# Sequence-state products turned round, and the recurrent group put in another order

## The chip, the cores and the metric

The kernel runs on one core of a Trainium2 chip. The metric is the device time of one execution in microseconds (us). The shown time before is the median of three runs.

## What is computed

A trunk of two layers over a prompt of 256 tokens and 8 sequences of 4 new tokens: SwiGLU, token mixing, SwiGLU. Token mixing holds attention and a recurrent part, the SSD scan, and the change lies in the scan alone. Cut to what matters:

```python
def ssd_scan(x, dt, a_head, bmat, cmat, h0):
    # h_t = exp(dt*A) h_{t-1} + dt * x_t B_t^T,  y_t = h_t C_t
    seg = a_cs[:, :, :, None] - a_cs[:, :, None, :]
    decay = exp(where(causal, seg, -inf))
    cb = einsum('bclgn,bcsgn->bclsg', cc, bc)
    y_diag = einsum('bclsgr,bcsgrp->bclgrp', cb[..., None] * decay, xdt)
    states = einsum('bclgn,bclgrp->bcgrpn', bc, xdt * to_end[..., None])
    h_last, h_prev = scan(step, h0, (states, chunk_decay))
    y_off = einsum('bclgn,bcgrpn->bclgrp', cc, h_prev) * exp(a_cs)[..., None]
    return y_diag + y_off, h_last
```

For the 8 sequences `h0` is an input (`state_ssm`), 8 x 32 heads x 64 x 128 numbers per layer, which is read, multiplied by `C` for `y_off`, advanced and written out.

## The kernel before, in words

Every engine has its own program, written out in order, and semaphores between them; nothing is reordered by a scheduler. The scan of a layer is a stage of 8 groups (4 heads each). A group `g` has two state tiles, `2g` and `2g+1`, each of 128 partitions (head and its 64 rows) by 8 sequences by 128; three buffers `h0` hold them. On each engine, in the order of the program:

- **PE** (TensorE), lines 2063 to 2138: after `y_read` of the group before, turns `x`, multiplies `B` by `C` (L2073), turns the fourfold copies `four` (L2076) and `B`; 8 steps of `fill`; the mid-state product (L2088); after `m_ready` the products with the decays (L2095, L2100), `h_mid` (L2104) and the end state (L2108, L2109), whose end raises `y_product`. Then for each of the two tiles: wait for the loaded state, turn its 8 sequences (L1807), `fill`, wait for ACT's copy `h0_t`, and 8 products, each with a sequence's 128x128 turned state as weights and 28 columns of `C` streaming past (L2127). Last the state update's products (L2135), which raise `state_product`, and 5 more fill steps.
- **fill** (L2045): the projections for the gates `z` and `g`, 24 tiles a layer in one PSUM bank, 8 steps each and 3 products a step (L1666 to L1668); 24 steps a group. ACT copies each finished tile out (`side`, L968 to L982; every other one of `z` ends with a Silu over the pair).
- **ACT** (ScalarE), lines 1001 to 1030: `b_tm`, `b_diag`, `h_mid`, `h_end`, the two copies `h0_t` (L1023), `side`, `decay_exps` of the next group (L987, Exp, with a table load when the last function was Silu), and `side_high`, the upper half `w_hi` of the next weight unit (L759). In an even group `side_high(3g+1)` stands between the two copies of `h0_t`, ahead of `decay_exps`.
- **DVE** (VectorE), lines 1442 to 1534: `xdt`, `xdte`, the product with `silu_z` (L1419), the decays times `cbm` (L1474, L1477, raising `m_ready`), the prompt's output (L1484 to L1493), `decays` of the next group (L1421), `side_low` (L1078, the lower half `w_lo`, which waits for ACT's `w_hi`), the samples' output (L1504 to L1510, raising `y_read`) and the new states (L1522, 16 instructions).
- **POOL** (GpSimd), lines 1637 to 1653: writes each new state tile out (L1647) when DVE has made it, and loads the tile three later into the same buffer (L1652) when that write has landed. So tile `2g+3` is asked for after the write of tile `2g`.
- **SP** (SyncE) loads the weight units `w_raw` and, after `seg_ready`, the decay sums of a later group.

Each layer has 12 weight units in the stage; the split of a unit into `w_hi` and `w_lo` must end before `fill` reaches it.

Of the kernel before, what the change touches and what calls it, by code (L numbers as in the profile page):

```python
# [19 lines left out]
ALU = mybir.AluOpType  # L20
# [98 lines left out]
def constants():  # L119
# [14 lines left out]
    pick = (i[:, None] % TS // NT == 2 * (i[:, None] // TS) + np.arange(2)[None]).astype(f)  # L134
# [55 lines left out]
def trunk(nc, x_prompt, x_sample, cache_kv_w128, cache_kv_w512, cache_kv_w2048, state_conv, state_ssm,  # L190
# [53 lines left out]
    pick = place("pick", [P, 2])  # L244
# [100 lines left out]
    dec = [r(f"dec{n}", [P, HPG, P]) for n in range(2)]  # L345
    four = r("four", [P, 3, 4, TS])
    dec_s = r("dec_s", [TS, HPG, TS])
# [4 lines left out]
    e_off = r("e_off", [P, 2, P])  # L352
# [11 lines left out]
    assert r.now <= R1 + 33024, r.now - R1  # L364
    y_sq = place("y_sq", [P, KI, T], at=R2 + 4 * 1152)
# [7 lines left out]
    with ExitStack() as ctx:  # L373
# [120 lines left out]
        h0_product = sem("h0_product", KI)  # L494
# [255 lines left out]
        def _(act):  # L750
# [83 lines left out]
            with act.Fori(0, DEPTH) as l:  # L834
# [152 lines left out]
                def decay_exps(g):  # L987

                    wait(act, seg_ready, l, g + 1)
                    for c in range(2):  # L990
                        last = act.activation(dec[c][:], dec[c][:], ACT.Exp)
                    last.then_inc(dec_ready.sem, 1)
                    act.activation(dec_s[:], dec_s[:], ACT.Exp)
                    wait(act, sums_in, l, 64 * (g + 1))
                    act.activation(e_off[:], e_sums[g % 2][:, :, 0:P], ACT.Exp)
# [78 lines left out]
        def _(dve):  # L1074
# [155 lines left out]
            with dve.Fori(0, DEPTH) as l:  # L1230
# [190 lines left out]
                def decays(g):  # L1421

                    if g == 0:
                        wait(dve, xbc_ready, l, XBC_UNITS)
                    else:
                        wait(dve, b_turned, l, g)
                    dve.tensor_copy(four[:, 0:2], flat[:, 2 * g:2 * g + 2, TP:T].unsqueeze(2).broadcast_to((P, 2, 4, TS)))
                    dve.tensor_copy(four[:, 2], flat[:, TILE_B + g, TP:T].unsqueeze(1).broadcast_to((P, 4, TS)))\
                        .then_inc(four_ready.sem, 1)
                    wait(dve, sums_in, l, 64 * (g + 1))  # L1430
                    for c in range(2):
                        for h in range(HPG):
                            dve.tensor_scalar(dec[c][:, h, :], sums[:, h, c, :],
                                              sums_tm[:, c, HPG * g + h:HPG * g + h + 1], 0.0,
                                              ALU.subtract, ALU.min)
                    for h in range(HPG):
                        last = dve.tensor_scalar(dec_s[:, h, :], sums_s[:, h, 0:TS],
# [8 lines left out]
                for g in range(G):  # L1446
# [37 lines left out]
                    dve.tensor_tensor(off_t[:], off, e_off[:], ALU.mult)  # L1484
# [10 lines left out]
                    if g % 2:  # L1495
                        side_low(3 * g)
# [725 lines left out]
```

## Time and profile before

| what | value |
|---|---|
| median of three runs | 2206.45 us (2205.55 to 2212.36) |
| profiled execution | 2209.1 us, its span 2207.5 us |
| PE busy, weight loads busy | 91%, 87% |
| DVE, ACT, POOL busy | 57%, 40%, 14% |
| granted TensorE clock, mean | 0.953 of full speed |
| scan stage, each layer | 198.6 us, from 542.9 to 741.5 and from 1614.7 to 1813.3 |

The two scan stages hold 18% of the span. PE's busy share is counted from pipelined instructions with modelled ends; how long a group takes is read from the time between the same instruction in two groups.

### The profile page before, as it was taken

How to read it: one execution, taken by the hardware profiler on the slowest of the kernel's cores; microseconds unless marked ns; L12 is line 12 of the kernel's file. 1: busy time of each engine (PE TensorE's matmuls, PEld its weight loads, DVE VectorE, ACT ScalarE, POOL GpSimd, SP SyncE). 2: the span in 40 equal slices, each digit the busy share in tenths (PEclk: the TensorE clock that was granted, in tenths of full speed). 3: DMA queues.
4: the chain of work that ended last, by engine and by line, in shares of the span. 5: the costliest groups of instructions: out<-in, count | busy, mean ns of one | idle time of the engine just before them, and what ended most of it. 6: DMA issues, size and time to landing. Idle time of an engine off the chain costs nothing.

```text
span 2207.5 us, 37873 instructions
## 1 busy us (share of the span) xinstructions
PE 2013.7 (91%) x14778; PEld 1925.5 (87%) x14778; DVE 1268.9 (57%) x2002; ACT 885.5 (40%) x1091; POOL 307.6 (14%) x160
## 2 busy tenths in 40 slices
PE   6999899997999888999989998998889988899996
PEld 5999898886888788999989998897878887899996
DVE  3664535776777472765366534547866766456633
ACT  3332343466444432433243234344744444243322
POOL 2000001211111265000000000012211115610000
PEclk9999998998999999999999999999989999999998
DMA  7554464343566333554444445454345652435442
GB/s 194 169 170 154 129 207 128 121 143 122 170 176 175 108 134 116 162 164 151 153 154 158 165 140 177 142 163 130 112 141 168 197 159 101 144 125 169 154 153 69
DMA packets 251422, 329.33 MB, mean 149 GB/s; under 512 B 12446, under 2 KB 222702, under 8 KB 251194
## 3 DMA queue, kind: packets, MB, share of 16 engines
q1 hardware_dynamic: 239000, 286.41, 41.1%
q0 software_dynamic: 11520, 40.36, 6.4%
q8 instruction: 80, 1.31, 0.2%
q10 hardware_dynamic: 776, 0.87, 0.1%
q14 instruction: 46, 0.38, 0.1%
HBM read 303.56 MB, written 26.41 MB: 149 GB/s over the span
## 4 chain that ended last, share of the span: by engine, by line
PE 68%; DVE 11%; issue 10%; ACT 3%; POOL 3%; DVEq 2%; DMA 2%; SPq 1%; POOLq 0%; ACTq 0%
PE ps L1666 19%; PE ps L1668 19%; PE ps L1667 19%; PE ps L1807 3%; POOL w_lo L1588 3%; DVE h L1522 2%; PE ps L2127 2%; ACT w_hi L759 2%; DVE w_lo L1078 1%; PE ps L1766 1%; PE ps L2095 1%; DVE dec L1474 1%; PE ps L2135 1%; DVE xdte L1462 1%; PE ps L2001 1%
## 5 line engine op out<-in xcount | busy, mean ns | idle before, releaser
L1666 PE MATMUL ps<-u_hi,w_hi 128*128 128x288 f32 x2736 | 835.4, 305 | 39.9 <-DVE u_lo L1126 13.2
L1667 PE MATMUL ps<-u_lo,w_hi 128*128 128x288 f32 x2736 | 819.5, 300 | 0.0
L1668 PE MATMUL ps<-u_hi,w_lo 128*128 128x288 f32 x2736 | 816.9, 299 | 0.0
L759 ACT ACTIVATE w_hi<-w_raw 128x2048 fp32r<-128x2048 f32 x237 | 453.7, 1914 | 752.1 <-PE ps L1668 733.0
L1078 DVE TENSOR_TENSOR w_lo<-w_raw,w_hi 128x2048 fp32r<-128x2048 f32 x188 | 430.3, 2289 | 373.7 <-ACT w_hi L759 373.6
L1666 PEld LDWEIGHTS ps<-u_hi,w_hi 128*128 128x128 f32 x2736 | 526.2, 192 | 52.1 <-issue 33.3
L1667 PEld LDWEIGHTS ps<-u_lo,w_hi 128*128 128x128 f32 x2736 | 527.0, 193 | 0.2
L1668 PEld LDWEIGHTS ps<-u_hi,w_lo 128*128 128x128 f32 x2736 | 526.9, 193 | 0.0
L1588 POOL TENSOR_TENSOR w_lo<-w_raw,w_hi 128x2048 fp32r<-128x2048 f32 x49 | 225.2, 4596 | 396.1 <-ACT w_hi L759 396.1
L1666 PE MATMUL ps<-h_hi,w_hi 128*128 (+1 forms) x704 | 210.2, 299 | 14.8 <-DVE w_lo L1078 14.8
L1667 PE MATMUL ps<-h_lo,w_hi 128*128 (+1 forms) x704 | 209.5, 298 | 0.0
L1668 PE MATMUL ps<-h_hi,w_lo 128*128 (+1 forms) x704 | 209.4, 297 | 0.0
L1666 PEld LDWEIGHTS ps<-h_hi,w_hi 128*128 128x128 f32 x704 | 134.0, 190 | 16.6 <-DVE w_lo L1078 10.7
L1668 PEld LDWEIGHTS ps<-h_hi,w_lo 128*128 128x128 f32 x704 | 134.2, 191 | 0.0
L1667 PEld LDWEIGHTS ps<-h_lo,w_hi 128*128 128x128 f32 x704 | 134.1, 191 | 0.0
L1624 POOL DMA_DIRECT2D out_dram<-kv_p x6 | 4.1, 681 | 843.2 <-DVE kv_s L1303 843.0
L1324 DVE SCALAR_TENSOR_TENSOR acc<-flat,conv_wt,acc 128x312 f32<-128x312 f32 x192 | 104.5, 586 | 7.3
L1666 PE MATMUL ps<-y_hi,w_hi 128*128 128x288 f32 (+1 forms) x256 | 79.4, 310 | 8.9 <-POOL w_lo L1588 8.9
L1162 DVE TENSOR_TENSOR b_normed<-ps,rinv 128x576 f32<-128x576 f32 x44 | 33.3, 757 | 85.7 <-PE ps L1668 85.7
L1667 PE MATMUL ps<-y_lo,w_hi 128*128 128x288 f32 (+1 forms) x256 | 77.7, 304 | 0.0
L1668 PE MATMUL ps<-y_hi,w_lo 128*128 128x288 f32 (+1 forms) x256 | 77.7, 304 | 0.0
L1522 DVE SCALAR_TENSOR_TENSOR h<-h,e_s,ps 128x128 f32<-128x128 f32 x256 | 69.0, 343 | 3.4
(296 smaller groups left out, 2440.6 us busy)
## 6 DMA issues: line engine op xcount, KB each, us to landing
w_raw<-in_ffn_w_dram SPq DMA_DIRECT2D x126, 1024.0 KB, 5.0
w_raw<-in_w_in_dram SPq DMA_DIRECT2D x82, 1024.0 KB, 5.3
out_dram<-h POOLq DMA_DIRECT2D x32, 512.0 KB, 4.2
w_raw<-in_w_ssd_out_dram SPq DMA_DIRECT2D x16, 1024.0 KB, 4.9
h<-in_state_ssm_dram POOLq DMA_DIRECT2D x26, 512.0 KB, 4.7
kv_in<-in_cache_kv_w_dram SPq DMA_DIRECT2D x32, 256.0 KB, 4.2
sums<-decay_sums SPq DMA_DIRECT2D x16, 512.0 KB, 3.9
w_raw<-in_w_o_dram SPq DMA_DIRECT2D x8, 1024.0 KB, 4.9
```

The source lines that it names most:

```text
L759: act.activation(w_hi[s][:], raw[s][:], ACT.Copy).then_inc(hi_ready[s].sem, 1)
L1078: dve.tensor_tensor(w_lo[s][:], raw[s][:], w_hi[s][:].bitcast(F32), ALU.subtract)\
L1162: dve.tensor_tensor(b_normed[:], ps[:, bank:bank + 2, 0:T], rinv_2, ALU.mult)\
L1324: last = dve.scalar_tensor_tensor(out=dst, in0=src, scalar=tap, in1=dst, op0=ALU.mult, op1=ALU.add)
L1462: dve.tensor_tensor(xdte[:, n, :].rearrange("p (h e) -> p h e", h=HPG), xdt[:, c, :].rearrange("p (h e) -> p h e", h=HPG), to_end[:, n, he ...
L1522: last = dve.scalar_tensor_tensor(out=h0[tile % 3][:, b, :], in0=h0[tile % 3][:, b, :], scalar=e_s[g % 2][:, t, TS + b:TS + b + 1], in1=ps ...
L1588: pool.tensor_tensor(w_lo[s][:], raw[s][:], w_hi[s][:].bitcast(F32), ALU.subtract)\
L1666: pe.matmul(out, wh, hi, start=first, stop=False)
L1667: pe.matmul(out, wh, lo, start=False, stop=False)
L1668: return pe.matmul(out, wl, hi, start=False, stop=last)
L1807: return pe.transpose(out, src, square[0:p, 0, 0:p])
L2127: last = pe.matmul(ps[:, 3, at:at + OFF_W], h0_t[:, b, :], fc[:, TP + b * NT:TP + b * NT + OFF_W], start=True, stop=True)
```

## The change

Three things are changed.

1. **The product with the sequence states.** The turned state (128 x 256 x 4) is now what streams, and the 32 columns of `C` are the weights: four products of 256 columns, each in its own 32 output partitions, in one bank (`state_rows`). This forms every token with every sequence; ACT copies the bank to `r_rows` (128x512), and four products with a constant 0/1 matrix in `pick` (now 128x66, before 128x2) take out each token's own sequence.
2. **The order of the group.** On PE the first state is turned before the mid-state product and the second right after it, both ahead of the decay products; the fill steps are cut 4, 4, 4, 4 and 8. On DVE `decays` of the next group moves ahead of the prompt's output. On ACT the copies `four` come over from DVE, and `decay_exps` now stands ahead of `side_high(3g+1)`.
3. **Two sets** of `dec`, `dec_s` and `e_off`, for even and odd groups, in the space of `conv_out`; so ACT (group 0) and DVE (group 1's decays) wait for the write of `conv_out`.

The diff, cut to its core:

```diff
-    pick = (i[:, None] % TS // NT == 2 * (i[:, None] // TS) + np.arange(2)[None]).astype(f)
+    pick = np.zeros((P, 2 + 2 * TS), f)
+    pick[:, 0:2] = i[:, None] % TS // NT == 2 * (i[:, None] // TS) + np.arange(2)[None]
+    for half in range(2):
+        own = (i[:, None] % TS == j[None]) & (j[None] // NT == 4 * half + i[:, None] // TS)
+        pick[:, 2 + half * TS:2 + half * TS + TS] = own
...
+                def copies_of_four(g):
+
+                    if g == 0:
+                        wait(act, xbc_ready, l, XBC_UNITS)
+                    act.activation(four[:, 0:2], flat[:, 2 * g:2 * g + 2, TP:T].unsqueeze(2)
+                                   .broadcast_to((P, 2, 4, TS)), ACT.Copy)
+                    act.activation(four[:, 2], flat[:, TILE_B + g, TP:T].unsqueeze(1).broadcast_to((P, 4, TS)),
+                                   ACT.Copy).then_inc(four_ready.sem, 1)
...
+                    turned_state(2 * g)
                     if g and g % 2 == 0:
                         side_high(3 * g - 1)
                     side(3 * g)
                     wait(act, h_mid_product, l, g + 1)
                     act.activation(h_mid[:], ps[:, 7, 0:256], ACT.Copy).then_inc(h_mid_ready.sem, 1)
+                    turned_state(2 * g + 1)
                     if g % 2:
                         side_high(3 * g)
...
-                    for t in range(2):
-                        wait(act, h0_turned, l, 2 * g + t + 1)
-                        act.activation(h0_t[:], ps[:, 4:6, :].rearrange("p k (b c) -> p (k b) c", c=P), ACT.Copy)\
-                            .then_inc(h0_t_ready.sem, 1)
-                        if t and g + 1 < G:
-                            decay_exps(g + 1)
-                        side(3 * g + 1 + t)
-                        if t == 0 and g % 2 == 0:
-                            side_high(3 * g + 1)
+                    if g == 0:
+                        wait(act, conv_done_out, l, 32)
+                    wait(act, r_product, l, g + 1)
+                    act.activation(r_rows[:], ps[:, 6, :].rearrange("p (t c) -> p t c", t=2), ACT.Copy)\
+                        .then_inc(r_ready.sem, 1)
+                    side(3 * g + 1)
+                    if g + 1 < G:
+                        copies_of_four(g + 1)
+                        decay_exps(g + 1)
+                    if g % 2 == 0:
+                        side_high(3 * g + 1)
+                    side(3 * g + 2)
...
                         .then_inc(m_ready.sem, 1)
+                    if g + 1 < G:
+                        decays(g + 1)
                     if g and g % 2 == 0:
                         side_low(3 * g - 1)
+                    if g % 2:
+                        side_low(3 * g)
 
                     wait(dve, y_product, l, g + 1)
...
-                    if g % 2:
-                        side_low(3 * g)
-                    if g + 1 < G:
-                        decays(g + 1)
                     if g % 2 == 0:
                         side_low(3 * g + 1)
 
-                    wait(dve, h0_product, l, 2 * g + 2)
+                    wait(dve, h0_product, l, g + 1)
...
-                    filled = fill(filled, 8)
+                    filled = fill(filled, 4)
+
+                    def turn_state(tile):
+
+                        if tile < 3:
+                            wait(pe, h0_in[tile], l, 16)
+                        else:
+                            wait(pe, h0_later[tile % 3], l, 16 * (tile // 3))
+                        for b in range(NB):
+                            last = turn(ps[:, 4 + b // 4, (b % 4) * P:(b % 4 + 1) * P], h0[tile % 3][:, b, :])
+                        last.then_inc(h0_turned.sem, 1)
+
+                    def state_rows(t):
+
+                        wait(pe, h0_t_ready, l, 2 * g + t + 1)
+                        of_part = h0_t[:].rearrange("p (f j) c -> p j f c", j=4)
+                        for j in range(4):
+                            last = pe.matmul(ps[TS * j:TS * j + TS, 6, t * 256:(t + 1) * 256], fc[:, TP:T], of_part[:, j],
+                                             start=True, stop=True)
+                        return last
+
+                    if g:
+                        wait(pe, state_read, l, 4 * g - 1)
+                    turn_state(2 * g)
+                    filled = fill(filled, 4)
 
                     wait(pe, xdt_ready, l, g + 1)
                     wait(pe, b_ready, l, g + 1)
                     pe.matmul(ps[:, 7, 0:256], b_tm[:, 0, :], xdte[:, 0, :], start=True, stop=True)\
                         .then_inc(h_mid_product.sem, 1)
+                    if g:
+                        wait(pe, state_read, l, 4 * g)
+                    state_rows(0)
+                    turn_state(2 * g + 1)
+                    filled = fill(filled, 4)
+
                     wait(pe, m_ready, l, g + 1)
...
                     last.then_inc(y_product.sem, 1)
-
-                    if g:
-                        wait(pe, state_read, l, 4 * g)
+                    state_rows(1).then_inc(r_product.sem, 1)
+                    filled = fill(filled, 4)
+
+                    wait(pe, r_ready, l, g + 1)
                     for t in range(2):
...
-                        for b in range(NB):
-                            at = 384 + t * TS + b * NT
-                            last = pe.matmul(ps[:, 3, at:at + OFF_W], h0_t[:, b, :],
-                                             fc[:, TP + b * NT:TP + b * NT + OFF_W], start=True, stop=True)
-                        last.then_inc(h0_product.sem, 1)
+                        out = ps[:, 3, 384 + t * TS:384 + (t + 1) * TS]
+                        for f in range(2):
+                            last = pe.matmul(out, r_rows[:, t, f * P:(f + 1) * P], pick[:, 2 + f * TS:2 + (f + 1) * TS],
+                                             start=f == 0, stop=f == 1)
+                    last.then_inc(h0_product.sem, 1)
...
                     last.then_inc(state_product.sem, 1)
-                    filled = fill(filled, 5)
+                    filled = fill(filled, 8)
```

Where instructions now stand. First ACT in an even group (group 2), from the copy `h_end` on; `w_hi` is the weight half made by `side_high(3g+1)`, `dec`, `e_off` and `e_s` are the next group's Exps. Before:

```order
L1019 ACTIVATE h_end<-ps 128x256 [waits h_end_out]
L1023 ACTIVATE h_t<-ps 128x1024 [waits h0_turned]
L979 ACTIVATE silu_z<-ps 128x288 [waits unit_done1]
L982 ACTIVATE silu_z<-silu_z 128x576
L759 ACTIVATE w_hi_52<-w_raw_50 128x2048 [waits unit_done1,raw_in1]
L1023 ACTIVATE h_t<-ps 128x1024 [waits h0_turned]
L991 ACT_TABLE_LOAD
L991 ACTIVATE dec_152<-dec_152 128x512 [waits seg_ready]
```

And now:

```order
L1049 ACTIVATE h_end<-ps 128x256 [waits h_end_out]
L1054 ACTIVATE r_rows<-ps 128x512 [waits r_product]
L991 ACTIVATE silu_z<-ps 128x288 [waits unit_done1]
L994 ACTIVATE silu_z<-silu_z 128x576
L1016 ACTIVATE four<-flat 128x256
L1018 ACTIVATE four<-flat 128x128
L1003 ACT_TABLE_LOAD
L1003 ACTIVATE dec_odd_172<-dec_odd_172 128x512 [waits seg_ready]
L1003 ACTIVATE dec_odd_173<-dec_odd_173 128x512
L1005 ACTIVATE dec_s_odd<-dec_s_odd 32x128
```

The two copies `h_t` have left this place, and the copies `four`, the table load and the Exps have moved ahead of `w_hi`, which follows four rows further on, after `e_off` and `e_s`.

Then DVE in the same group, from the last of the prompt's output to the samples' output; `w_lo` is `side_low(3g+1)`. Before:

```order
L1493 SCALAR_TENSOR_TENSOR flat<-flat,skip,off_t 128x128
L1427 COPY four<-flat 128x256 [waits b_turned]
L1428 COPY four<-flat 128x128
L527 REGISTER_ALU
L1433 TENSOR_SCALAR dec_152<-sums,sums_tm 128x128 [waits sums_in]
L1433 TENSOR_SCALAR dec_152<-sums,sums_tm 128x128 x3
L1433 TENSOR_SCALAR dec_153<-sums,sums_tm 128x128 x4
L1437 TENSOR_SCALAR dec_s<-sums_s,sums_tm 32x32 x4
L1078 TENSOR_TENSOR w_lo_54<-w_raw_50,w_hi_52 128x2048 [waits hi_ready1]
L1504 TENSOR_TENSOR off_s<-ps,e_s_168 128x64 [waits h0_product]
```

And now:

```order
L1527 SCALAR_TENSOR_TENSOR flat<-flat,skip,off_t 128x128
L1111 TENSOR_TENSOR w_lo_54<-w_raw_50,w_hi_52 128x2048 [waits hi_ready1]
L1534 TENSOR_TENSOR off_s<-ps,e_s_168 128x64 [waits h0_product]
L1536 TENSOR_TENSOR off_s<-off_s,ps 128x64
L1540 SCALAR_TENSOR_TENSOR flat<-flat,skip,off_s 128x32 x2
```

The decays have left this place for an earlier one, and `w_lo`, with its wait for ACT's `w_hi`, still stands ahead of the samples' output.

Last PE in the same group, around the turn of the second state (`h_2_146`, loaded by POOL, semaphore `h0_later2`). Before, 20 rows and more behind the decay products L2095:

```order
L2127 MATMUL ps<-flat,h_t 128x28 [waits h0_t_ready]
L2127 MATMUL ps<-flat,h_t 128x28 x7
L1807 MATMUL ps<-square,h_2_146 128x128 [waits h0_later2]
L1807 MATMUL ps<-square,h_2_146 128x128 x7
L527 REGISTER_ALU
```

And now, ahead of them (L2155):

```order
L2142 MATMUL ps<-xdte,b_tm 128x256 [waits b_ready,xdt_ready]
L539 REGISTER_ALU [waits state_read]
L2131 MATMUL ps<-h_t,flat 32x256 [waits h0_t_ready]
L2131 MATMUL ps<-h_t,flat 32x256 x3
L1837 MATMUL ps<-square,h_2_146 128x128 [waits h0_later2]
L1837 MATMUL ps<-square,h_2_146 128x128 x7
```

The wait for the second state's load has moved from behind `y_product` to a place between the mid-state product and the decay products.

## Rows read from the trace of the kernel before

**Rows 1.** The page: the chain that ended last, shares of the span by engine.
```profile
PE 68%; DVE 11%; issue 10%; ACT 3%; POOL 3%; DVEq 2%; DMA 2%; SPq 1%; POOLq 0%; ACTq 0%
```

**Rows 2.** Windows: stretch, length, busy PE PEld DVE ACT POOL, clock, DMA share, GB/s.
```profile
542.90:564.50 21.60, 19.52 (x175) 18.13 (x175) 12.01 (x38) 14.18 (x25) 1.82 (x3) 1.00 0.61 170
736.40:741.50 5.10, 2.22 (x16) 2.00 (x16) 4.31 (x16) 2.81 (x4) 0.90 (x1) 1.00 0.04 12
542.90:741.50 198.60, 179.47 (x1513) 166.57 (x1513) 139.01 (x428) 91.37 (x158) 31.84 (x38) 0.97 0.60 172
1614.70:1813.30 198.60, 179.39 (x1512) 166.49 (x1512) 139.00 (x428) 91.42 (x158) 31.89 (x38) 0.97 0.60 172
```

**Rows 3.** Timeline of DVE, groups 4 and 5: start, length, engine, line, out<-in, [idle before].
```profile
653.93 0.43 DVE L1484 TENSOR_TENSOR off_t<-ps,e_off 128x256 f32<-128x256 f32 x1 [0.87 <-PE ps L2109]
...
661.01 2.29 DVE L1078 TENSOR_TENSOR w_lo<-w_raw,w_hi 128x2048 fp32r<-128x2048 f32 x1 [2.46 <-ACT w_hi L759]
663.94 0.23 DVE L1504 TENSOR_TENSOR off_s<-ps,e_s 128x64 f32<-128x64 f32 x1 [0.65 <-PE ps L2127]
...
665.05 4.43 DVE L1522 SCALAR_TENSOR_TENSOR h<-h,e_s,ps 128x128 f32<-128x128 f32 x16
...
677.90 0.42 DVE L1484 TENSOR_TENSOR off_t<-ps,e_off 128x256 f32<-128x256 f32 x1 [3.07 <-PE ps L2109]
...
688.77 1.38 DVE L1522 SCALAR_TENSOR_TENSOR h<-h,e_s,ps 128x128 f32<-128x128 f32 x5
```

**Rows 4.** Timeline of POOL, groups 2 and 5, and the landing times of its 26 state loads.
```profile
592.16 0.91 POOL L1647 DMA_DIRECT2D out_dram<-h  x1 [12.48 <-DVEq L1534]
...
596.77 0.89 POOL L1652 DMA_DIRECT2D h<-in_state_ssm_dram  x1 [2.06 <-DMA out_dram<-h]
...
668.46 0.91 POOL L1647 DMA_DIRECT2D out_dram<-h  x1 [12.67 <-DVEq L1534]
...
674.11 0.89 POOL L1652 DMA_DIRECT2D h<-in_state_ssm_dram  x1 [3.03 <-DMA out_dram<-h]
...
DMA to landing us min/median/max: 4.5/4.7/5.9
```

**Rows 5.** Timeline of PE, group 5, and the value products of the samples' attention.
```profile
674.88 1.09 PE L2095 MATMUL ps<-dec,xdt 128*64 128x128 f32 x16 [1.36 <-DVE dec_s L1477]
...
677.70 1.04 PE L1807 MATMUL ps<-square,h 128*128 128x128 f32 x8
678.49 0.38 PE L1666 MATMUL ps<-u_hi,w_hi 128*128 128x288 f32 x1
...
681.76 1.86 PE L2127 MATMUL ps<-flat,h_t 128*128 128x28 f32 x16
...
435.89 1.85 PE L1987 MATMUL ps<-kv_in,p_wide 128*32 128x256 f32 x28
```

**Rows 6.** Timeline of ACT, group 4, from `h_end` on.
```profile
654.01 0.38 ACT L1019 ACTIVATE h_end<-ps 128x256 f32<-128x256 f32 x1 [3.76 <-PE ps L2109]
...
658.49 0.68 ACT L982 ACTIVATE silu_z<-silu_z 128x576 f32<-128x576 f32 x1
659.08 1.90 ACT L759 ACTIVATE w_hi<-w_raw 128x2048 fp32r<-128x2048 f32 x1
...
661.90 1.28 ACT L991 ACT_TABLE_LOAD   x1
663.20 1.15 ACT L991 ACTIVATE dec<-dec 128x512 f32<-128x512 f32 x2
...
664.76 0.25 ACT L998 ACTIVATE e_s<-e_sums 128x80 f32<-128x80 f32 x1
```

**Rows 7.** Windows around two idle stretches of PE; columns as in Rows 2.
```profile
738.40:741.40 3.00, 0.18 (x2) 0.00 (x0) 2.37 (x9) 2.71 (x4) 0.90 (x1) 1.00 0.03 10
741.40:744.90 3.50, 3.44 (x15) 3.44 (x16) 2.00 (x1) 1.47 (x1) 0.89 (x1) 0.56 0.93 273
1835.30:1841.70 6.40, 3.82 (x28) 3.48 (x27) 3.71 (x1) 2.18 (x1) 0.00 (x0) 1.00 0.24 82
```

More of the change, by code:

```diff
@@ L243, in trunk @@
     small = place("small", [TS, 6 * TS + NB])
-    pick = place("pick", [P, 2])
+    pick = place("pick", [P, 2 + 2 * TS])
     ident, ones, tri, sgt = (square[:, n, :] for n in range(4))
@@ L344, in trunk @@
     r = Plan(R1 + 33024)
-    dec = [r(f"dec{n}", [P, HPG, P]) for n in range(2)]
+    dec = [[r(f"dec{n}", [P, HPG, P]) for n in range(2)]]
     four = r("four", [P, 3, 4, TS])
-    dec_s = r("dec_s", [TS, HPG, TS])
+    dec_s = [r("dec_s", [TS, HPG, TS])]
     assert r.now <= R2
@@ L364, in trunk @@
     assert r.now <= R1 + 33024, r.now - R1
+    r = Plan(R1)
+    r_rows = r("r_rows", [P, 2, 2 * P])
+    dec.append([r(f"dec_odd{n}", [P, HPG, P]) for n in range(2)])
+    dec_s.append(r("dec_s_odd", [TS, HPG, TS]))
+    e_off.append(r("e_off_odd", [P, 2, P]))
+    assert r.now <= R1 + 16384
     y_sq = place("y_sq", [P, KI, T], at=R2 + 4 * 1152)
@@ L990, in decay_exps @@
                     for c in range(2):
-                        last = act.activation(dec[c][:], dec[c][:], ACT.Exp)
+                        last = act.activation(dec[g % 2][c][:], dec[g % 2][c][:], ACT.Exp)
                     last.then_inc(dec_ready.sem, 1)
-                    act.activation(dec_s[:], dec_s[:], ACT.Exp)
+                    act.activation(dec_s[g % 2][:], dec_s[g % 2][:], ACT.Exp)
                     wait(act, sums_in, l, 64 * (g + 1))
-                    act.activation(e_off[:], e_sums[g % 2][:, :, 0:P], ACT.Exp)
+                    act.activation(e_off[g % 2][:], e_sums[g % 2][:, :, 0:P], ACT.Exp)
                     if g >= 2:
@@ L998, in decay_exps, with turned_state @@
                     act.activation(e_s[g % 2][:], e_sums[g % 2][:, :, P:], ACT.Exp).then_inc(e_ready.sem, 1)
+                def copies_of_four(g):
[5 more added lines that the diff above has]
+                                   ACT.Copy).then_inc(four_ready.sem, 1)
+                def turned_state(tile):
+                    wait(act, h0_turned, l, tile + 1)
+                    act.activation(h0_t[:], ps[:, 4:6, :].rearrange("p j (b c) -> p (j b) c", b=4), ACT.Copy)\
+                        .then_inc(h0_t_ready.sem, 1)
                 wait(act, kv_out, l, 16 * 6)
+                copies_of_four(0)
                 decay_exps(0)
@@ L1421, in decays @@
                 def decays(g):
[L1423 to L1429, printed above, removed]
+                    if g == 1:
+                        wait(dve, conv_done_out, l, 32)
                     wait(dve, sums_in, l, 64 * (g + 1))
@@ L1436, in decays @@
                     for h in range(HPG):
-                        last = dve.tensor_scalar(dec_s[:, h, :], sums_s[:, h, 0:TS],
+                        last = dve.tensor_scalar(dec_s[g % 2][:, h, :], sums_s[:, h, 0:TS],
                                                  sums_tm[0:TS, 2, HPG * g + h:HPG * g + h + 1], 0.0,
@@ L2094, in _ @@
                             at = c * 256 + (h // 2) * P
-                            pe.matmul(ps[half, 0, at:at + P], xdt[:, c, h * HD:(h + 1) * HD], dec[c][:, h, :],
+                            pe.matmul(ps[half, 0, at:at + P], xdt[:, c, h * HD:(h + 1) * HD], dec[g % 2][c][:, h, :],
                                       start=True, stop=True)
@@ L2099, in _ @@
                         at = 320 + (h // 2) * TS
-                        pe.matmul(ps[half, 3, at:at + TS], xdt_s[0:TS, h * HD:(h + 1) * HD], dec_s[:, h, :], start=True,
-                                  stop=True)
+                        pe.matmul(ps[half, 3, at:at + TS], xdt_s[0:TS, h * HD:(h + 1) * HD], dec_s[g % 2][:, h, :],
+                                  start=True, stop=True)
                     wait(pe, h_mid_ready, l, g + 1)
@@ L2110, in _ @@
                     last.then_inc(y_product.sem, 1)
-                    if g:
-                        wait(pe, state_read, l, 4 * g)
+                    state_rows(1).then_inc(r_product.sem, 1)
+                    filled = fill(filled, 4)
+                    wait(pe, r_ready, l, g + 1)
                     for t in range(2):
-                        tile = 2 * g + t
-                        if tile < 3:
-                            wait(pe, h0_in[tile], l, 16)
-                        else:
-                            wait(pe, h0_later[tile % 3], l, 16 * (tile // 3))
-                        for b in range(NB):
-                            last = turn(ps[:, 4 + b // 4, (b % 4) * P:(b % 4 + 1) * P], h0[tile % 3][:, b, :])
-                        last.then_inc(h0_turned.sem, 1)
-                        filled = fill(filled, 3 if t else 8)
-                        wait(pe, h0_t_ready, l, tile + 1)
-                        for b in range(NB):
-                            at = 384 + t * TS + b * NT
-                            last = pe.matmul(ps[:, 3, at:at + OFF_W], h0_t[:, b, :],
-                                             fc[:, TP + b * NT:TP + b * NT + OFF_W], start=True, stop=True)
-                        last.then_inc(h0_product.sem, 1)
+                        out = ps[:, 3, 384 + t * TS:384 + (t + 1) * TS]
[3 more added lines that the diff above has]
+                    last.then_inc(h0_product.sem, 1)
                     wait(pe, h_end_ready, l, g + 1)
```

16 lines of the change are left out of this document (10 added, 6 removed).

## The prediction

> **What bounds the kernel now.** I read the page's chain first: PE holds 68% of what ended last [rows 1]. That is the whole program, and the change touches only the scan stage, so next come windows over the two stages: 198.6 us in each layer, at a mean clock of 0.97 [rows 2]. What bounds a group there is read from the timelines, by two points. **V** is where DVE begins the new states (L1522); just before it, it has raised `y_read`, for which PE's next group waits. **Y** is where DVE begins the prompt's output (L1484), released by PE's last product of the end state. In even group 4 Y is 653.93 and V 665.05; then odd group 5 has Y at 677.90 and V at 688.77 [rows 3]. So even Y to V takes 11.1 us, odd 10.9, and V to the next Y 12.9: 47.7 us for a pair. In Y to V stand the two turned states, ACT's copies and the 28-column products, one after the other on PE. In the even one DVE meanwhile waits 2.46 us for ACT's `w_hi`, splits the weight unit until 663.3, and waits 0.65 us more for PE [rows 3]: the split is nearly as late as PE's products.
>
> **The products.** Removed are 16 fp32 products of 28 columns a group; the trace shows two records for each, and 16 records take 1.86 us [rows 5], so 3.7 us of PE a group. `state_rows` is not in the trace; nearest is L1987, also 256 columns into strips of 32 output partitions: 28 records in 1.85 us, or, less the last one's 0.4, 0.05 us each [rows 5]. Its 8 records a tile cost 0.5 us. At the other end, strips that don't overlap: 8 turns of 128 columns go in 0.79 us [rows 5], so 0.2 a record at 256 columns and 1.6 us a tile. I take 0.5, by the row of the same shape. The 8 records that pick rows load 128 columns of weights as L2127's do: 0.9 us. PE is left with 1.8 us a group less. Had PE's work been the bound, that would be 29 us over 16 groups. But two orders now bind.
>
> **The second state's load, V to Y.** It was turned behind Y, and is now turned ahead of the decay products, without which there is no Y. Its load begins only when an older tile has been made and written. From V to the write's issue are 3.4 us (665.05 to 668.46), from there to the load's issue 4.6 and 5.65 us, 5.1 in the mean, and the landing takes 4.7 [rows 3, 4]: V + 13.2. PE is there sooner. Before, it went from V to the decay products in 9.8 us (665.05 to 674.88), with 13 fill steps and its waits for DVE [rows 3, 5]; now up to the second turn there are 3 steps more (0.4 each, by 8 from 678.49 to 681.76), a turn of 0.8 and 0.5 of `state_rows`, less the 1.36 us wait that now comes later: 11 us after an odd group. After an even one the 8 steps at the group's end lie ahead of V, and it is some 8. So PE waits 2 to 5 us, then needs 0.8 for the turn, 1.65 for 4 steps and 3.0 from the decay products to Y (674.88 to 677.90) [rows 3, 5]. V to Y: 13.2 + 0.8 + 1.65 + 3.0 = 18.7 us against 12.9, in 7 of a layer's 8 groups.
>
> **The odd group, Y to V.** `state_rows` 0.5, 4 steps 1.65, the picks 0.9, then DVE's output 1.1 (663.94 to 665.05 [rows 3]) and 0.1 of signals: 4.3 us against 10.9. ACT's `h_end` (0.38) and `r_rows` (128x512, between that and the Silu's 0.68 [rows 6]; I take 0.6) fit beside the 4 steps.
>
> **The even group, Y to V.** DVE's order is: prompt's output, `w_lo`, samples' output. `w_lo` waits for `w_hi`, and ACT now does the copies of `four` and the Exps first. ACT's chain: the fill tile is complete at Y + 2.15; copy and drain 0.5, Silu 0.6 (658.49 to 659.08): Y + 3.25. `four` is one 128x256 copy of 0.4 and one of half the size, 0.55 together; table load 1.3, Exps 1.8 (663.20 to 665.01), `w_hi` 1.9: Y + 8.8. DVE adds `w_lo` 2.3 and the output 1.1: V is Y + 12.2, against 11.1 [rows 3, 6]. PE's 8 steps at the end are over by Y + 7.3, and it stands 5 us waiting for `y_read`. So what was removed on PE lies under that wait. A quoted price would change the sum here: the Trainium skill, ScalarE: Activation LUTs, section What ACT_TABLE_LOAD costs, gives about 2.7 us for a switch. By that the sum would be 14 us higher (five loads in the chains of a layer, 1.4 us each, two layers); the row's 1.28 us decides.
>
> **Group 0.** Before, V came 21.6 us after the start [rows 2]; an even chain of 11.1 and one table load more (1.3) put Y at 9.2. Now PE does 4 more steps, two turns and `state_rows` ahead of Y, 3.8 us, and waits for the first state, asked for as the stage begins: PE is there after 3.4 us, the landing takes 4.5 to 5.9 [rows 4], so 1 to 2.5; I take 2. Y is 15.0, V 15.0 + 12.2 + 1.3 = 28.5.
>
> **At nothing:** the copies and decays that leave DVE's middle (2.8 us stood beside its wait for `w_hi`, and stay beside PE's load wait); the second set of decays, since PE is at the load when they are ready; the waits for `conv_out`, whose write starts with the stage, 20 us before ACT's `r_rows`; `pick`, 34 KB once instead of 1 KB.
>
> **The sum.** A layer: 28.5 + 4 odd groups of (18.7 + 4.3) + 3 even ones of (18.7 + 12.2) + the 5.1 of the end [rows 2] = 218.3 us against 198.6: +19.7, or +39.4 in two. To that comes the clock. In two idle stretches of 3 us, the clock stood at 0.56 for 3.5 us after one, and did not fall after the other [rows 7]. A fall so costs 1.5 us of PE. The waits of 5 us at `y_read` are followed by slack at the load. The wait at the load in an odd group, the longer one, is followed by Y's chain; I count one fall in each, 4 x 1.5 x 2 = 12 us, and leave those of even groups to the range. Total +51.4. The profiled execution took 2209.1, its span 2207.5, and lies 2.65 above the median; against the median the forecast is 2206.45 + 51.4 = **2258 us**.
>
> **The rivals.**
> 1. *The clock falls at every load wait*, 7 a layer: 21 us instead of 12, 2267 us. The row at 738 speaks for it, the one at 1835 against [rows 7]. The Trainium skill, TensorE: Matmul & The Clock Gate, section HAM oscillation, describes just this, a wait for data in each turn of a loop that throttles the next each time; the trace agrees in one of two rows. Chance 0.18.
> 2. *Strips that do not overlap*: 1.1 us behind Y in every group, +18: 2276 us. L1987 speaks against it [rows 5]. Chance 0.06.
> 3. *The loads are not late*, because POOL's write and load go quicker than 13.2 us. V to Y would be 11 or 8 + 5.45, that is 16.4 and 13.5 (I take 14.5, since PE may wait for `xdte` there); a layer is 28.5 + 4 x 18.8 + 3 x 28.6 + 5.1 = 194.6, two together 8 us less: 2198 us, faster. It decides below some 9 to 11 us from V to landing; the shortest that the rows allow is 3.4 + 4.6 + 4.5 = 12.5 [rows 3, 4]. Chance 0.05.
> 4. *The weight split is out of the chain* (the change does not put ACT's `w_hi` behind the Exps in effect, because ACT reaches it early): all 8 groups go as odd ones, 15.0 + 4.3 + 7 x 23.0 + 5.1 = 185.4, 26 us less: 2180 us. It needs ACT ready before Y + 2, where the order has 5.6 us of work ahead of `w_hi`. Chance 0.04.
>
> **How the numbers follow.** The forecast has the remaining 0.67. Low end: no falls, 39.4, and each load 0.7 us quicker as in rival 3's shortest, 14 x 0.7: +30, and some 4 us for a first state that is in time: 2232; I go to 2230. High end: rivals 1 and 2 give 2267 and 2276, both together 2285. So 2230 to 2285 leaves out the two faster rivals and some of the tails. About 0.3% (6.6 us) is what a measurement of this kernel tells from no change. Faster 0.09 (rivals 3 and 4), same 0.03 (a partly late load with no falls), slower 0.88.
>
> **What would show it.** In the changed kernel: the turn of the second state idle until a load lands some 13 us behind V; in even groups DVE's `w_lo` idle for 5 us or more behind `w_hi` with the Exps ahead of it on ACT, and PE idle for `y_read`; `state_rows` 8 records in 0.5 us; pairs of 54 us instead of 47.7; stages near 225 us. I am wrong if even groups show DVE's samples' output released by PE, or the second turn without a wait.

## The result and the profile after

The changed kernel takes 2267.4 us in the median against 2206.0 for the kernel before, timed with it, a ratio of 1.027 [1.025, 1.028]: 61 us slower. The forecast was 2258, slower, in a range of 2230 to 2285. The profiled execution took 2268.2 us with a span of 2266.6, 59.1 above the span before; the working below is against the spans. Of the executions timed for the next section, a single one of four_buffers took 4790.3 us, for a reason that is not known; its row is without it. Line numbers are now some 30 higher: V is L1552, Y is L1518.

The page's chain, to be held against [rows 1]:

```profile
PE 64%; issue 11%; DVE 7%; DMA 7%; ACT 4%; POOL 3%; DVEq 3%; SPq 1%; POOLq 0%; ACTq 0%
```

PE's share fell and DMA's rose from 2 to 7%: transfers now stand in the chain. The two scan stages, from the first turn to 5.1 us behind the last V (columns as in [rows 2]):

```profile
540.17:772.45 232.28, 185.86 (x1449) 165.36 (x1449) 138.17 (x414) 98.67 (x180) 34.25 (x38) 0.86 0.50 147
1642.28:1871.60 229.32, 184.34 (x1449) 163.94 (x1449) 138.09 (x414) 98.67 (x180) 34.25 (x38) 0.87 0.51 149
```

They were 198.6 us at a clock of 0.97. PE has 64 records fewer and is busy for longer, at a lower clock. Now one pair of groups, 2 and 3, on DVE:

```profile
611.79 0.42 DVE L1518 TENSOR_TENSOR off_t<-ps,e_off 128x256 f32<-128x256 f32 x1 [5.20 <-PE ps L2169]
...
620.78 2.29 DVE L1111 TENSOR_TENSOR w_lo<-w_raw,w_hi 128x2048 fp32r<-128x2048 f32 x1 [6.87 <-ACT w_hi L771]
622.99 0.22 DVE L1534 TENSOR_TENSOR off_s<-ps,e_s 128x64 f32<-128x64 f32 x1
...
623.91 4.42 DVE L1552 SCALAR_TENSOR_TENSOR h<-h,e_s,ps 128x128 f32<-128x128 f32 x16
...
645.50 0.42 DVE L1518 TENSOR_TENSOR off_t<-ps,e_off_odd 128x256 f32<-128x256 f32 x1 [1.27 <-PE ps L2169]
...
648.67 0.22 DVE L1534 TENSOR_TENSOR off_s<-ps,e_s 128x64 f32<-128x64 f32 x1 [1.04 <-PE ps L2178]
...
649.78 1.38 DVE L1552 SCALAR_TENSOR_TENSOR h<-h,e_s,ps 128x128 f32<-128x128 f32 x5
```

Even Y to V is 12.1 us, with 6.9 of idle time before `w_lo` (2.46 before, [rows 3]); `off_s` then follows without a wait, so PE's products are long done. V to Y is 21.6, odd Y to V 4.3. What `w_lo` waits for is on ACT, in the same group:

```profile
615.22 0.40 ACT L1016 ACTIVATE four<-flat 128x256 f32<-128x256 f32 x1
615.52 0.29 ACT L1018 ACTIVATE four<-flat 128x128 f32<-128x128 f32 x1
615.83 1.28 ACT L1003 ACT_TABLE_LOAD   x1
617.13 1.16 ACT L1003 ACTIVATE dec_odd<-dec_odd 128x512 f32<-128x512 f32 x2
...
618.85 1.89 ACT L771 ACTIVATE w_hi<-w_raw 128x2048 fp32r<-128x2048 f32 x1
```

`w_hi` starts 3.6 us after `four` does: copies, table load and Exps. PE in the same pair, fill steps left out:

```profile
624.05 1.11 PE L1837 MATMUL ps<-square,flat 128*128 128x128 f32 x4 [4.67 <-DVE flat L1540]
...
632.91 0.64 PE L2131 MATMUL ps<-h_t,flat 128*32 128x256 f32 x8
637.08 1.97 PE L1837 MATMUL ps<-square,h 128*128 128x128 f32 x8 [3.53 <-DMA h<-in_state_ssm_dram]
...
641.86 1.72 PE L2155 MATMUL ps<-dec_odd,xdt 128*64 128x128 f32 x16
```

PE stands 4.67 us for `y_read`, then 3.53 for the second state. The eight turns behind that wait take 1.97 us instead of 1.04, the decay products 1.72 instead of 1.09 [rows 5]. POOL's write and load, and the clock over the same time:

```profile
627.31 0.91 POOL L1677 DMA_DIRECT2D out_dram<-h  x1 [13.66 <-DVEq L1564]
...
632.08 0.90 POOL L1682 DMA_DIRECT2D h<-in_state_ssm_dram  x1 [2.15 <-DMA out_dram<-h]
```

```profile
619.10:624.00 4.90, 0.28 (x3) 0.04 (x1) 3.07 (x6) 1.94 (x2) 0.00 (x0) 0.87 0.00 0
624.00:629.30 5.30, 5.25 (x24) 4.97 (x25) 4.98 (x19) 0.96 (x4) 1.17 (x2) 0.50 0.74 229
629.30:633.50 4.20, 4.20 (x35) 3.43 (x34) 4.12 (x12) 1.82 (x3) 1.52 (x2) 0.97 0.74 217
633.50:637.00 3.50, 0.05 (x4) 0.00 (x0) 2.62 (x13) 0.00 (x0) 1.32 (x1) 0.91 0.80 204
637.00:642.30 5.30, 5.22 (x24) 4.95 (x26) 0.36 (x1) 2.82 (x2) 0.00 (x0) 0.50 0.66 199
```

V to the write's issue is 3.4 us, from there to the load's 4.8, and PE goes on 5.0 later: V + 13.2, the forecast to a tenth; that the last two terms, 5.1 and 4.7 in the forecast, are off by 0.3 either way and cancel is luck. But both waits are followed by 5.3 us at 0.50, the 1.2 GHz level. Each such fall costs 2.65 us of PE, where 1.5 was taken. Step by step, us:

| step | forecast | layer 0 | layer 1 |
|---|---|---|---|
| start to V, group 0 | 28.5 | 26.3 | 26.3 |
| odd Y to V | 4.3 | 4.3 | 4.3 |
| even Y to V | 12.2 | 12.1 | 12.1 |
| V to Y, mean of 7 | 18.7, and falls of 12 in all | 21.1 | 20.6 |
| stage | 218.3, and the falls | 232.3 | 229.3 |

### The profile page after: what moved, and what is told of

Same layout as the page of the kernel before. It is cut to its first block, busy times and chain, and to the rows that moved or that the text cites. A ratio compares the mean times of both kernels' runs of the same rounds, so it can differ in the third digit from the quotient of the medians.

```text
span 2266.6 us, 37633 instructions
## 1 busy us (share of the span) xinstructions
PE 2020.0 (89%) x14650; PEld 1917.5 (85%) x14650; DVE 1269.3 (56%) x1970; ACT 901.8 (40%) x1139; POOL 313.1 (14%) x160
## 4 chain that ended last, share of the span: by engine, by line
PE 64%; issue 11%; DVE 7%; DMA 7%; ACT 4%; POOL 3%; DVEq 3%; SPq 1%; POOLq 0%; ACTq 0%
PE ps L1696 19%; PE ps L1698 18%; PE ps L1697 18%; DMA h<-in_state_ssm_dram 3%; POOL w_lo L1618 3%; PE ps L1837 3%; DMA out_dram<-h 3%; DVE w_lo L1111 2%; ACT w_hi L771 2%; DVEq L1564 1%; PE ps L1796 1%; PE ps L2155 1%; PE ps L2048 1%; DMA w_raw<-in_ffn_w_dram 1%; DVE h L1552 1%
## 5 line engine op out<-in xcount | busy, mean ns | idle before, releaser
L1696 PE MATMUL ps<-u_hi,w_hi 128*128 128x288 f32 x2736 | 846.4, 309 | 37.9 <-DVE u_lo L1159 13.4
L1697 PE MATMUL ps<-u_lo,w_hi 128*128 128x288 f32 x2736 | 827.8, 303 | 0.0
L1696 PEld LDWEIGHTS ps<-u_hi,w_hi 128*128 128x128 f32 x2736 | 534.6, 195 | 56.9 <-issue 38.0
L1697 PEld LDWEIGHTS ps<-u_lo,w_hi 128*128 128x128 f32 x2736 | 534.8, 195 | 0.2
L1698 PEld LDWEIGHTS ps<-u_hi,w_lo 128*128 128x128 f32 x2736 | 534.9, 196 | 0.0
L1696 PE MATMUL ps<-h_hi,w_hi 128*128 (+1 forms) x704 | 210.1, 298 | 14.8 <-DVE w_lo L1111 14.8
L1837 PE MATMUL ps<-square,h 128*128 128x128 f32 x256 | 44.5, 331 | 47.7 <-DMA h<-in_state_ssm_dram 47.7
L1837 PEld LDWEIGHTS ps<-square,h 128*128 128x128 f32 x256 | 36.8, 170 | 55.5 <-DMA h<-in_state_ssm_dram 54.4
```

Source lines behind the costliest of these rows:

```text
L1696: pe.matmul(out, wh, hi, start=first, stop=False)
L1697: pe.matmul(out, wh, lo, start=False, stop=False)
L1698: return pe.matmul(out, wl, hi, start=False, stop=last)
L1837: return pe.transpose(out, src, square[0:p, 0, 0:p])
```

## The experiments

Three theories were set against each other. **A**: the two orders cost, by the load ahead of Y and the Exps ahead of `w_hi`, and the clock falls in the waits; the products are a gain that lies under them. **B**: the new products cost (strips, the hop over ACT). **C**: the clock is the whole loss. Ratios are against the kernel before, timed on the same chip; from the first to the last of these twelve kernels its median was 2208.6 to 2209.1 us. The changed kernel stands in comparisons with its 2267.4 us from above.

| kernel | median us | ratio [interval] | expected by A |
|---|---|---|---|
| products_alone | 2215.7 | 1.0036 [1.0018, 1.0053] | 2203 |
| order_alone | 2284.7 | 1.0364 [1.0343, 1.0384] | 2259 |
| w_hi_early | 2240.0 | 1.0158 [1.0141, 1.0175] | 2239 |
| w_lo_late | 2222.3 | 1.0065 [1.0046, 1.0085] | 2205 |
| keep_busy | 2242.8 | 1.0153 [1.0128, 1.0177] | 2234 |
| four_buffers | 2196.2 | 0.9939 [0.9914, 0.9964] | 2187 |
| turn_late | 2200.1 | 0.9964 [0.9946, 0.9982] | 2200 |
| both_late | 2156.4 | 0.9762 [0.9741, 0.9784] | 2150 |
| four_lo_late | 2146.6 | 0.9706 [0.9678, 0.9734] | 2133 |
| lows_spread | 2142.2 | 0.9699 [0.9672, 0.9725] | 2135 |
| spread_old_products | 2162.7 | 0.9780 [0.9754, 0.9805] | 2171 |
| four_spread | 2135.5 | 0.9663 [0.9638, 0.9687] | 2137 |

**1. The products in the old order, and the new order with the old products.**

```diff
 products_alone: the kernel before
-  8 x pe.matmul(ps[:, 3, at:at + OFF_W], h0_t[:, b, :], fc[...28 columns])      (each tile)
+  4 x pe.matmul(ps[TS*j:TS*j+TS, 6, t*256:(t+1)*256], fc[:, TP:T], of_part[:, j])
+  behind the second tile: r_product, ACT r_rows, r_ready, the picks
 order_alone: the changed kernel, the same edit the other way round
```

> The kernel before, in its old order, with the new products alone (four-part stream, copy r_rows, picks). Theory A (the cost is in the two orders and the clock that falls in their waits; the products themselves save PE time that is partly covered): odd groups lose 3.7 us of 28-column products and gain 1.0 of state_rows, about 0.95 for the hop over ACT and 0.9 of picks, so Y to V 10.9 - 0.9 = 10.0 us; even groups lose 1.86 behind the second copy h_t and gain 2.35, so 11.1 + 0.5; V to Y stays at 12.9. Total -3 us, 2203 us (2193 to 2213). Theory B (the new products, strips and the hop over ACT are what costs): 2240 us or more. Theory C (the clock): no new wait of 3 us on PE, so no more falls than before, 2206 us.

> The changed kernel with the old 28-column products in its new order: no r_rows, no picks; the first tile's products stand where state_rows(0) stood, the second's behind Y. Theory A: the load wait ahead of Y, the w_hi behind the Exps and the falls all stay, so V to Y stays at 20 to 21 us and even Y to V at 12.1; odd Y to V is 2.05 of the prompt's output and 1.1 of the samples', 3.3 us instead of 4.3, since the products (1.86) end under the prompt's output. Total 2259 us (2250 to 2270). Theory B: back near 2206 us, as the new products are gone.

The products alone cost 8 us by the ratio, not 60; the order alone costs 76. So B falls, and the order carries the loss. Against order_alone the changed kernel is 17 us faster: in the new order the products gain. Both medians lie outside what was expected (2193 to 2213 and 2250 to 2270). Each profiled execution is the fastest of its kernel (2205.6 us, the others up to 2223; 2276.6, the others up to 2288), so what the others lose beyond it can't be read. In products_alone's the two stages, first turn to V + 5.1, are 200.6 and 203.3 us, 6.6 above those before. The traces show one kind of reason: a place where work stood beside a wait. In products_alone odd Y to V is 10.3 (10.0 expected), even 12.7 to 13.4 (11.6). PE in its group 4:

```profile
655.12 0.64 PE L2141 MATMUL ps<-h_t,flat 128*32 128x256 f32 x8 [1.19 <-ACT h_t L1031]
656.48 1.91 PE L2148 MATMUL ps<-pick,r_rows 128*128 128x32 f32 x8 [0.72 <-ACT r_rows L1037]
```

Two waits, for `h_t` behind `w_hi` and for the hop, and then picks of 1.91 us; in the changed kernel they take 0.97. The window from 654.0 to 660.4 stands at a clock of 0.69 in the mean. In order_alone the second tile's 1.87 us of products come ahead of the fill steps, so ACT gets its fill tile 1.0 us later and all behind it: even Y to V 13.1. In odd groups the samples' output does end at Y + 3.1, but the new states then wait for PE's state products, which still stand behind the 4 steps: V is Y + 4.5.

**2. The even group.**

```diff
 w_hi_early, on ACT
                     side(3 * g + 1)
+                    if g % 2 == 0:
+                        side_high(3 * g + 1)
                     if g + 1 < G:
                         copies_of_four(g + 1)
                         decay_exps(g + 1)
-                    if g % 2 == 0:
-                        side_high(3 * g + 1)
 w_lo_late, on DVE: side_low(3 * g + 1) from ahead of the wait for h0_product to behind the new states
```

> The changed kernel with one move on ACT: in even groups w_hi stands ahead of the copies of four, the table load and the Exps. Theory A: w_hi starts 3.6 us earlier, so w_lo and V do; even Y to V 12.1 - 3.6 = 8.5 us, PE's wait for y_read falls from 4.7 to about 1 us and the clock no longer falls there; V to Y stays at 20 to 21 us, as the load wait sets it. 8 even groups in two layers: 2267 - 28 = 2239 us (2230 to 2248). Theory B: 2267 us, since products and hop are unchanged. Theory C (falls of the clock are the whole loss): the falls at y_read lie in slack and those at the loads stay, so 2267 us.

> The changed kernel with one move on DVE: in even groups w_lo stands behind the new states instead of ahead of the samples' output. Theory A: even Y to V becomes that of an odd group, 4.3 instead of 12.1 us; V to Y stays at 20 to 21 us, because w_lo's 2.3 us behind the new states end before the load does. 8 groups by 7.8 us: 2267 - 62 = 2205 us (2190 to 2220), about the time before. Theory B: 2267 us. Theory C: 2267 us less the falls at y_read, which lie in slack, so 2260 us or more.

w_hi_early came as expected: even Y to V 8.5, V to Y 20.6 in the mean, 2240 us. The Exps ahead of `w_hi` cost 27 us of the changed kernel, where C had expected no change; the clock is not the whole loss. w_lo_late lies just above its range of 2190 to 2220. All Y to V are 4.3 or less, but V to Y is 22.8 to 24.6 behind even groups. The timelines of SP, POOL and PE behind the V of 609.39:

```profile
616.64 0.39 SPq L553 DMA_DIRECT2D w_raw<-in_w_in_dram  x1
```

```profile
617.59 0.90 POOL L1682 DMA_DIRECT2D h<-in_state_ssm_dram  x1 [2.18 <-DMA out_dram<-h]
```

```profile
625.08 1.97 PE L1837 MATMUL ps<-square,h 128*128 128x128 f32 x8 [4.35 <-DMA h<-in_state_ssm_dram]
```

The end of `w_lo` frees the raw buffer, and SP asks for 1 MB of weights 1 us ahead of the state load. That load is issued 8.2 us behind V, as in the changed kernel, but PE goes on 7.5 us later instead of 5.0. DMA issues of the pair, first w_lo_late, then the changed kernel, with KB and median landing:

```profile
w_raw<-in_w_in_dram SPq DMA_DIRECT2D x1, 1024.0 KB, 6.5
h<-in_state_ssm_dram POOLq DMA_DIRECT2D x2, 512.0 KB, 7.1
```

```profile
h<-in_state_ssm_dram POOLq DMA_DIRECT2D x2, 512.0 KB, 5.0
```

**3. The clock.**

```diff
                     state_rows(0)
+                    if g:
+                        for _ in range(34):
+                            turn(ps[:, 0, 0:P], ident)
                     turn_state(2 * g + 1)
```

> The changed kernel, nothing moved, with 34 transposes of the identity into a free PSUM column range on PE between state_rows(0) and the wait for the second state's load (from group 1 on; about 0.1 us each by the 8 turns in 0.79, so 3.4 us): they do no work for the result and fill PE's wait. Theory A: the load still lands some 13 us behind V, but the clock no longer falls in the wait, so turn, 4 steps and decay products go at full speed: V to Y 18.7 to 19 us instead of 21, 14 groups by 2.4: 2234 us (2225 to 2250). If the clock is no cause of the difference between 18.7 and 21 (landing alone, or PE's own work): 2267 us or more.

```profile
635.04 3.93 PE L1837 MATMUL ps<-square 128*128 128x128 f32 x34
638.81 1.04 PE L1837 MATMUL ps<-square,h 128*128 128x128 f32 x8
```

The clock in the same stretch, columns as in [rows 2]:

```profile
637.00:639.00 2.00, 2.00 (x21) 2.00 (x19) 0.88 (x6) 0.00 (x0) 0.21 (x1) 1.00 0.71 158
639.00:641.00 2.00, 2.00 (x18) 2.00 (x17) 0.00 (x0) 1.12 (x2) 0.00 (x0) 1.00 0.98 317
```

With the wait filled, the same eight turns take 1.04 us instead of 1.97, again at V + 13.1, and all V to Y but one in each layer (20.3) are 19.0 to 19.7, 19.5 in the mean. The kernel does 238 useless transposes a layer and is 25 us faster for it. So the falls at the loads cost at least about that much. Of the 9 us that are missing against the 2234 expected, 5 lie in the transposes: in 10 of the 14 groups they end behind the load, and the second turn starts at V + 13.5 in the mean instead of 13.2. A chain that the prediction had not named shows as well. DVE in odd group 3:

```profile
642.74 2.29 DVE L1111 TENSOR_TENSOR w_lo<-w_raw,w_hi 128x2048 fp32r<-128x2048 f32 x1 [4.86 <-ACT w_hi L771]
644.95 0.42 DVE L1518 TENSOR_TENSOR off_t<-ps,e_off_odd 128x256 f32<-128x256 f32 x1
```

Y starts as `w_lo` ends, with no wait for PE: in odd groups `w_hi` now stands behind the second state's copy `h_t` on ACT, and `w_lo` ahead of Y on DVE. From the turn to Y are 6.1 us there, where 5.45 was forecast, in each of 8 odd groups. It costs next to nothing here: Y to V is 3.7 instead of 4.3 in these groups, since PE's products do not wait for DVE's Y. The rest of the 9 us stays open.

**4. The load.** Two ways to take it out of V to Y.

```diff
 four_buffers: the changed kernel, its order kept
+    h0.append(r("h0_3", [P, NB, NS]))          (in conv_out's space, behind e_off_odd)
-                    for t in range(2 * g + 3, min(2 * g + 5, KI)):
+                    for t in range(2 * g + 4, min(2 * g + 6, KI)):
+  all t % 3 to t % 4; tile 3 loaded by POOL once conv_out is written
 turn_late: PE's turn_state(2 * g + 1) and its 4 fill steps to behind y_product,
            ACT's turned_state(2 * g + 1) to behind h_end
```

> The changed kernel, its order untouched, with a fourth state buffer in the free part of conv_out's space, so that POOL asks for tile 2g+4 after the write of tile 2g: each load is a whole group earlier. Theory A: the load wait goes from all groups. PE then comes to the second turn 10.4 us behind V after an odd group and 9.2 after an even one (both in the trace of the changed kernel), and needs 5.45 to Y: V to Y 15.9 and 14.6 instead of 20 to 23; odd Y to V stays 4.3, even 12.1. A layer 191 instead of 231 us, total 2187 us (2170 to 2205), faster than the kernel before. If the loads are not what sets V to Y (PE's own work, or the clock): 2240 us or more.

> The changed kernel with the second state's turn put back behind Y on PE (and its copy behind h_end on ACT); w_lo and w_hi stay where the change put them. Theory A: the load wait leaves V to Y, which DVE and the decay products then set as in the kernel before, 12.9 to 13.4 us instead of 20 to 23. Behind Y stand a turn (0.8), 4 steps (1.65), state_rows (0.5), 4 steps, the picks (0.9) and DVE's 1.1: odd Y to V 6.8 instead of 4.3; even 12.1 + 2.6 = 14.8, as the fill tile that ACT waits for ends later. A layer near 196 us, total 2200 us (2188 to 2218). Theory B (the new products): 2260 us or more. Theory C (only the clock): the falls at the loads go, 7 a layer by 2.5 us, so 2232 us.

Both are faster than the kernel before, by 0.6 and 0.4%. With four buffers PE waits for no load at all, and V to Y is 15.7 before even Y, as expected. Before odd Y it is 15.5 to 16.1 where 14.6 was expected: there DVE reaches Y straight from `w_lo`, by the chain found in 3, and Y to V is 3.7 instead of 4.3. Of PE's waits from 560 to 720 us the view shows one line, the even groups' `y_read`:

```profile
PE ps L1843 <- DVE flat L1541: 20.2, 4, 6.2
```

In turn_late the total is right, but two terms are not, and that they cancel is luck: V to Y is 14.3 to 14.5 in six of seven groups (12.9 to 13.4 expected), Y to V 5.4 to 7.0 in odd groups and 13.2 to 14.3 in even ones (6.8 and 14.8).

**5. Both, and a kernel that beats both.**

```diff
 both_late = turn_late + w_lo_late;  four_lo_late = four_buffers + w_lo_late
 lows_spread = turn_late, and on DVE
                         .then_inc(m_ready.sem, 1)
-                    decays(g + 1);  side_low(3 * g - 1) or side_low(3 * g)
+                    g odd: side_low(3 * g - 2);  g even: side_low(3 * g - 1)
+                    decays of dec_s(g + 1)
                     (the prompt's output)
-                    g even: side_low(3 * g + 1)
+                    decays of dec(g + 1);  g odd: side_low(3 * g)
                     wait(dve, h0_product, l, g + 1)
 spread_old_products = lows_spread with the 28-column products;  four_spread = lows_spread + four_buffers
```

> The changed kernel with both moves: the second turn behind Y, and w_lo of the even group behind the new states. Theory A: Y to V 6.8 us in all groups; V to Y 13.4 after an odd group; after an even one 2.3 us of w_lo stand in DVE's chain to the decay products, which no load wait covers now, so 15.2. A layer 173 us, total 2150 us (2135 to 2170), faster than both kernels. Theory B: 2200 us or more. Theory C: 2232 us as for the late turn alone.

> The four buffers and w_lo behind the new states in even groups. The late w_lo alone gave V to Y of 23 us after even groups, where 20 to 21 was expected; its trace shows the weight load that w_lo releases issued 1 us ahead of the state load, which then lands in 7.5 us instead of 5. Theory A with that: the state loads no longer stand in V to Y, so this collision costs nothing: Y to V 4.3 everywhere, V to Y 15.9 (PE) and DVE's chain with w_lo 15.2 under it. A layer 164 us, total 2133 us (2115 to 2155). If the late w_lo itself (DVE's chain) made the 23 us: V to Y stays at 18 or more after even groups, 2165 us or more.

> The changed kernel with the late turn, and on DVE the weight halves and decays set where its trace shows DVE waiting: w_lo of the even group moves into the next odd group, between m_ready and Y; the decays of dec move behind the prompt's output, those of dec_s stay ahead of Y; the odd group's w_lo follows the decays, ahead of the samples' output. Theory A: Y to V 6.8 us and V to Y 13.4 us in all groups, a layer 165 us, total 2135 us (2120 to 2160). Theory B: 2200 us or more.

> The kernel of lows_spread (late turn, weight halves and decays spread) with the old 28-column products in place of state_rows, r_rows and the picks. In lows_spread PE is 97% busy in the stage at full clock, so PE's work is now the bound. Theory A: 16 groups by the 1.8 us of PE that the new products save: 2142 + 29 = 2171 us (2158 to 2182). If products were worth nothing in any order: 2142 us.

> lows_spread with the fourth state buffer. Its waits for loads are 0.4 to 0.9 us in four groups of a layer, and PE is the bound otherwise: 2142 - 5 = 2137 us (2126 to 2145). If the loads still collide with more than the waits show: 2125 us or less.

four_lo_late answers what w_lo_late left open: V to Y behind even groups is 17.5 (18.7 behind group 0) instead of 23.4 in the mean. The state loads issued there still take 6.8 to 7.8 us, but PE no longer waits for them. So most of the excess was the load that landed late beside the other; the 1.7 us over the 15.7 of the other groups are put down to `w_lo` in DVE's chain, which was not tried by itself. In lows_spread pairs of groups take 41 us (47.7 before), the waits of PE for loads are 1.2 us at most, and the clock does not fall. One window from its first Y to its last, and the same of spread_old_products:

```profile
556.10:700.00 143.90, 139.72 (x1262) 123.53 (x1261) 122.39 (x373) 87.53 (x159) 28.45 (x33) 1.00 0.71 203
```

```profile
554.40:708.00 153.60, 149.24 (x1326) 141.42 (x1325) 122.64 (x373) 83.75 (x152) 29.17 (x34) 1.00 0.68 194
```

PE is busy 97% of both, so here its work is the bound, and the products are worth 20.5 us (2162.7 to 2142.2): 1.3 us in each of 16 groups, where 1.8 was expected. A fourth buffer takes the last waits for loads. four_spread, 2135.5 us, is 3.4% faster than the kernel before and 5.8% faster than the changed one.

## Why the prediction was right, and what was mis-sized

- **The load, V to Y.** Right in mechanism, place and time: in the mean of all 14 the second turn starts at V + 13.2 (12.5 to 14.75), after a wait of 2.5 to 4.6 us, and the wait goes with four buffers or a late turn. The size of V to Y, 18.7, is near the 19.5 that keep_busy shows with the clock held; with the falls it is 20.6 to 21.1.
- **The clock, +12.** The term that was mis-sized. The prediction counted one fall of 1.5 us in each odd group and put falls at every load into rival 1. They come at every load, and last longer than the 3.5 us of [rows 7]: 5.3 in the pair shown. From the second turn to Y the 14 groups take 7.7 us in the mean instead of 5.45, so V to Y beyond 18.7 adds 7 x 2.4 + 7 x 1.9 = 30 us; keep_busy gave 25 back and lost 5 by its own transposes. Rival 1's mechanism was the case, at a higher price; that its 2267 us is the measured time is luck, since its 21 us were 30, and 10 came back elsewhere (the terms below). The row that spoke against it was read too strongly: PE's idle stretch at 1835 is 2.6 us long (6.40 less 3.82 busy), not 3 [rows 7]. The Trainium skill, TensorE: Matmul & The Clock Gate, section HAM oscillation, describes a wait for data in each turn of a loop that throttles the next; the trace agrees at all 14 loads: 12 of the turns behind them take 1.89 to 1.97 us, and behind the two shortest waits (2.5 us) the turn takes 1.09, but the clock stands at 0.50 two microseconds on (607 to 609, 1708.9 to 1711).
- **The even group, 12.2.** Right: 12.1. The chain is the forecast one: ACT's `w_hi` releases DVE's `w_lo`, the samples' output follows, and PE stands 4.67 us at `y_read` (5 forecast). The table load is 1.28 us, and Exps follow at once (615.83 to 617.13). By the 2.7 us of the Trainium skill, ScalarE: Activation LUTs, section What ACT_TABLE_LOAD costs, Y to V would have been 13.6, as an estimate.
- **The odd group, 4.3.** Right: `state_rows` takes 0.57 to the next start (0.5), `r_rows` 0.60, the picks 0.97. The strips overlap; rival 2 is out.
- **Group 0, 28.5.** Too long by 2.2 a layer. The first state was there in time, and no wait stands at its turn, where 2 us had been put: Y comes at 13.6 instead of 15.0. From there to V it is 12.7 instead of 13.5.
- **Outside the stages, 0.** Both stages together are 64.4 us longer, the span 59.1: 5.3 came back outside. Layer 0's stage starts 2.7 us earlier, where the kernel before stood at a clock of 0.50 from 524 to 540 us and the changed one from 524 to 534; 3.4 more lie between the stages, and 0.8 are lost behind the second. Why stays open: no run was made on that.
- The sum so reads 51.4 + 17.8 (V to Y beyond the 12) - 4.4 (group 0) - 0.4 (even groups) - 5.3 = 59.1 us.
- Rivals 3 and 4 named the two moves that make the kernel faster, and two runs made them true by hand: four_buffers took 2196 us (2198 by rival 3), w_lo_late 2222 (2180 by rival 4, a sum without falls of the clock and without the late load of experiment 2).

## What to carry over

A reordering is read by what the moved instruction waits for: a load that follows a write into the same buffer is as late as the end of the last use of that buffer, wherever its consumer is moved. What work taken from an engine is worth depends on the waits around it: the same products cost 8 us in the old order, and saved 17 in the changed one and 20 in one that keeps PE busy. When a wait is moved into a chain, price the slow clock behind it too, and look for what releases transfers at the same moment.

## What was not expected of the hardware

- After waits of 3.5 and 4.7 us PE ran 5.3 us at 0.50 (1.2 GHz), and even waits of 2.5 us were followed by a fall; [rows 7] showed 3.5 us at 0.56 after an idle 3.0, and no fall after an idle 2.6. What decides it was not tried.
- Transposes without use in the wait, 3.93 us of them, keep the clock at 1.00, and the kernel is 25 us faster with them.
- Loads of 512 KB land in 7.1 us in the median instead of 5.0 where 1 MB of weights was asked for 1 us earlier on another queue.
